# Output projection in tile order with the second norm behind each tile, and the modulation products in 21 of 24 gate steps

### What is the reference?

```
for l in range(DEPTH):                                # DEPTH = 2
    mod_l = silu(c) @ ada_w[l] + ada_b[l]             # six vectors of 1024: shift, scale, gate, twice
    mod_c = silu(c_ctx) @ ada_w[l] + ada_b[l]
    ...
    m = g0 * ya + g1 * yb + g2 * yc                   # gates g are sigmoids of h @ w_in
    x = x + gt1 * (m @ w_out[l])                      # output projection, gated residual
    h2 = modulate(rms_norm(x, norm2_g[l]), sh2, sc2)  # the second norm
    x = x + gt2 * peer_ffn(h2, ...)                   # 128 gathered experts for each token
    (the same for the context tokens in layer 0)
return rms_norm(x, final_g)
```

### Which lines change?

The output projection goes tile by tile (the first two tiles keep their left halves ahead of their right halves), and the norm of a tile follows its right half on every engine; the transposes of tile k-1 stand behind the matmuls of tile k, and those of the last tile at the end. The 80 blocks of modulation products are spread over the first 21 gate steps, and `mod_columns` runs in the 22nd.

```diff
+DOT_STEPS = 3 * KB - 3
...
+        def out_order(l):
+            first = [(0, 0), (1, 0), (0, 1), (1, 1)]
+            return first + [(k, half) for k in range(2, live_tiles(l)) for half in range(2)]
...  TensorE, out_projection
-                for x in range(2 * nt):
-                    half, k = x // nt, x % nt
-                    if k == 0:
+                for x, (k, half) in enumerate(out_order(l)):
+                    if x in (0, 2):
                         pe.wait_ge(s_wo[half], 32 * (l + 1))
...
                     mm.then_inc(g_z, 1)
+                    if half == 1 and k:
+                        if l == 0 and k == 1:
+                            pe.wait_ge(t_row, 1)
+                        turn(2 * l + 1, k - 1, 4, 4)
+                turn(2 * l + 1, live_tiles(l) - 1, 4, 4)
...
                 out_projection(l)
-                norm(2 * l + 1, live_tiles(l))
                 experts(l)
...  ScalarE
-                norm(2 * l + 1, live_tiles(l))
+                for k in range(live_tiles(l)):
+                    root(2 * l + 1, k, slice(k, k + 1))
+                    turned(2 * l + 1, k, 4, 4)
...  VectorE, merge
-                        for j in range(n_lat * e // (3 * KB), n_lat * (e + 1) // (3 * KB)):
+                        for j in range(n_lat * e // DOT_STEPS, min(n_lat, n_lat * (e + 1) // DOT_STEPS)):
                             mod_dots(FIRST + j)
-                if l == 0:
-                    mod_columns()
+                        if e == DOT_STEPS:
+                            mod_columns()
...  VectorE, out_projection
                     if half:
                         dve.wait_ge(g_x, gx_base[l] + x + 1)
                         square(k)
+                        mean_square(slice(k, k + 1))
+                        inverse_root(2 * l + 1, k, slice(k, k + 1))
+                        if k == 0:
+                            dve.wait_ge(n_in[2 * l + 1], 16 * 2 * streams(2 * l + 1, 0))
+                        scale_shift(2 * l + 1, k)
...
-                norm(2 * l + 1, live_tiles(l))
```

More of the change, by code:

```diff
@@ L283, in build @@
         bt_count = lambda l: NT + live_tiles(l)
-        ss_base = [0, 1, 2, 4, 5, 6]
+        ss_base = [0, 1, 1 + NT, 3 + NT, 3 + NT + LT, 4 + NT + LT]
         q_base = [before(l, live_tiles) for l in range(DEPTH + 1)]
@@ L787, in out_projection @@
                 pe.wait_ge(m_m, 2 + 3 * KB * (l + 1))
-                nt = live_tiles(l)
-                for x in range(2 * nt):
-                    half, k = x // nt, x % nt
-                    if k == 0:
+                for x, (k, half) in enumerate(out_order(l)):
+                    if x in (0, 2):
                         pe.wait_ge(s_wo[half], 32 * (l + 1))
```

### Where does the old version spend its time?

How to read it: one execution, slowest core, us unless ns; L and a number is a source line. 1 busy time by engine, 2 the same in 40 slices (tenths; PEclk the granted TensorE clock), 3 DMA queues, 4 the chain that set the end, 5 groups by cost and what they waited for, 6 DMA issues and landing times.

```text
span 5059.1 us, 40815 instructions
## 1 busy us (share of the span) xinstructions
PE 4318.7 (85%) x12169; PEld 2041.5 (40%) x12169; DVE 3303.8 (65%) x8021; ACT 1230.8 (24%) x3178; POOL 1482.3 (29%) x1365
## 2 busy tenths in 40 slices
PE   7979999979888888877799998878978888788876
PEld 3545555434333333333344443545433333333322
DVE  3256464357777777777877774255267777777776
ACT  1245000012222222222222221244112222222221
POOL 0000011014444444444444441000024444444443
PEclk8997999989999999999999999988989999999999
DMA  5110344249999999999999996100359999999998
GB/s 194 52 43 7 113 156 168 95 165 420 417 420 420 406 417 416 412 420 413 406 418 421 421 420 256 59 34 31 130 232 421 420 417 417 415 416 416 410 420 353
DMA packets 231679, 1529.20 MB, mean 302 GB/s; under 512 B 26922, under 2 KB 27690, under 8 KB 63042
## 3 DMA queue, kind: packets, MB, share of 16 engines
q0 software_dynamic: 195872, 1384.26, 66.6%
q1 hardware_dynamic: 35444, 142.68, 7.6%
q10 hardware_dynamic: 176, 0.08, 0.0%
HBM read 1515.30 MB, written 11.62 MB: 302 GB/s over the span
## 4 chain that ended last, share of the span: by engine, by line
PE 45%; DMA 28%; DVE 19%; ACT 4%; issue 3%; POOL 0%; SPq 0%; DVEq 0%; ACTq 0%; POOLq 0%
DMA arena<-in_peer_uv,expert_u 27%; PE PS L838 16%; DVE arena L1426 8%; PE PS L777 5%; PE PS L623 4%; PE PS L640 3%; PE PS L796 3%; PE PS L782 2%; PE PS L810 2%; PE PS L761 2%; PE PS L711 2%; PE PS L701 2%; PE PS L665 1%; PE PS L745 1%; ACT arena L1085 1%
## 5 line engine op out<-in xcount | busy, mean ns | idle before, releaser
L838 PE MATMUL PS<-arena 128*128 128x512 f32 x5120 | 2407.7, 616 | 534.3 <-ACT arena L1085 533.1
L1515 POOL DMA_INDIRECT arena<-in_peer_uv,expert_u x1280 | 1439.1, 1124 | 2660.9 <-PE PS L838 1787.4
L1426 DVE CUSTOM_DVE_ANT_0 arena<-arena,H 128x1024 f32<-128x1024 f32 x1280 | 1544.1, 1224 | 461.7 <-DMA arena<-in_peer_uv,expert_u 443.1
L838 PEld LDWEIGHTS PS<-arena 128*128 128x128 f32 x5120 | 958.3, 195 | 1892.0 <-issue 1126.4
L1080 ACT ACTIVATE arena<-arena 128x2 f32<-128x2 f32 x640 | 130.3, 204 | 2117.3 <-DVE arena L1426 2117.1
L1085 ACT ACTIVATE arena<-ident,arena 128x128 f32<-128x128 f32 x1280 | 444.0, 394 | 146.3 <-DVE arena L1429 145.6
L810 PE MATMUL PS<-arena 128*128 128x512 f32 (+1 forms) x768 | 311.7, 524 | 1.4 <-ACT arena L908 1.4
L1506 POOL DMA_DIRECT2D modb<-in_ada_t x76 | 40.1, 528 | 813.9 <-DVEq L81 813.9
L1429 DVE TENSOR_TENSOR arena<-arena 128x2 f32<-128x2 f32 x640 | 103.4, 162 | 243.7 <-ACT arena L1080 243.7
L810 PEld LDWEIGHTS PS<-arena 128*128 128x128 f32 x768 | 146.8, 192 | 178.0 <-issue 175.0
L623 PE MATMUL PS<-arena 128*128 128x512 f32 (+1 forms) x544 | 197.2, 523 | 12.4 <-DMA arena<-in_w_tok 10.8
(11 more groups left out here) (165 smaller groups left out, 3878.7 us busy)
## 6 DMA issues: line engine op xcount, KB each, us to landing
modb<-in_ada_t POOLq DMA_DIRECT2D x80, 512.0 KB, 4.0
arena<-in_peer_uv,expert_u POOLq DMA_INDIRECT x1280, 13.0
arena<-in_wqs SPq DMA_DIRECT2D x32, 576.0 KB, 8.1
arena<-in_wgb SPq DMA_DIRECT2D x24, 512.0 KB, 10.6
H<-in_wgb SPq DMA_DIRECT2D x4, 2304.0 KB, 9.4
arena<-in_wgb SPq DMA_DIRECT2D x4, 2304.0 KB, 9.1
arena<-in_w_tok SPq DMA_DIRECT2D x4, 2048.0 KB, 13.5
arena<-in_wqk SPq DMA_DIRECT2D x8, 1024.0 KB, 4.9
```

Of the source, the lines that this page charges most:

```text
L838: mm = pe.matmul(PS[:, 2 * e + half, :], diag[:, c % DIAGS, :], UV[:, c % RING, D + half * 512:D + (half + 1) * 512], start=x == 0, stop=x ...
L1426: dve.tensor_tensor_reduce(row, row, H[:, k, :], 1.0, 0.0, ALU.mult, ALU.add, act_in[:, e, s:s + 1]).then_inc(u_dot, 1)
L1515: pool.indirect_dma_start(UV[:, c % RING, :], None, t["peer_uv"][l], bass.IndirectOffsetOnAxis(ap=expert_u[:, n % AHEAD, s:s + 1], axis=0) ...
```

### How fast was the old version?

| what | us |
|---|---|
| time of the kernel, median of 3 runs (5053.57 to 5061.38) | 5056.53 |
| the profiled execution: its own time / its span | 5060.95 / 5059.1 |
| layer 0: last VectorE step of the merge ends, first matmul of the output projection starts | 939.93, 947.77 |
| layer 0: output projection, 947.8 to 1032.0: TensorE busy, VectorE busy | 84.07, 21.41 of 84.20 |
| layer 0: loads of the right half of `w_out` (two of 1024 KB) issued; median time to landing | 939.96; 6.0 |
| layer 0: `gt` rows issued; first gated half tile on VectorE starts, which waited for them | 951.86; 958.05 |
| layer 0: first 32 matmuls of the query projection after the norm, the next 32 | 12.45, 10.34 |
| layer 1: output projection, 3627.7 to 3683.0: TensorE busy, VectorE busy | 55.20, 13.38 of 55.30 |
| expert stage, `DMA arena<-in_peer_uv`: share of the chain that ended last | 27% |

### What happened to the run time?

Run time stayed within half a per cent, down by 0.44%.

The kernel after the change took 5025.25 us in the median of 5 runs (5021.52 to 5042.90), against 5054.43 us before (5 runs, 5049.77 to 5061.38). The ratio is 0.9956, 95% interval 0.9940 to 0.9972, which is 22 us less (14 to 30). The two medians lie 29 us apart; what follows goes by the ratio, which has an interval. The prediction said 18 us less and 5038.5 us, range 5029 to 5048: the gain lies within the interval, the median 4 us under the range.

A forecast was written before the change was run, and what follows sets the result against it. The prediction took the kernel, where changed, as bound by a chain across engines while TensorE idles in three places. Its terms, 7.3 + 1.5 + 6.9 + 3.3 - 1 = 18 us, gave 5038.5 us, range 5029 to 5048.

The forecast's parts named there:

- The end of the merge: Layer 0, last merge addition: products combined two steps earlier let TensorE go on at about 940.2, not 947.5; 7.3 us gained.
- The warmer head of the projection: Start of layer 0's output projection: a shorter pause ahead spares about 1.5 us of slow matmuls.
- The norms: Last projection matmul to query projection: 21.0 and 15.2 us fall to 14.1 and 11.9, gaining 6.9 and 3.3 us.
- The clock behind the pause: Last transposes and first query matmuls may run at the lower clock after a 6 us pause; 1 us taken as lost.
- the forecast of 18 us: Whole kernel: the local gains less the clock loss sum to 18 us and should reach the end; chance of faster 0.86.
- the charge for transposes: Projections: transposes moved between matmuls cost TensorE about 1.1 us a tile, 5.5 us in layer 0 and 3.3 in layer 1.
- The time itself: Whole kernel after the change: 5038.5 us, range 5029 to 5048.
- The strongest way to a slower kernel: Eight inner tiles: each transpose waits some 6 us for its norm, 48 us against 18 gained, 5086 us; slower 0.03.

### Why was the prediction right on the gain, and where it missed?

**The cause.** The gain comes from waits of TensorE that were taken away at three places, and it adds up from them. With the modulation products alone, the turn from merge to output projection in layer 0 fell from 7.84 to 0.22 us. With the tile-by-tile projection and norm alone, projection and norm together fell from 105.13 to 96.22 us in layer 0 and from 70.50 to 65.59 us in layer 1. With the whole change, these three stretches and the first blocks of the query projection behind the two norms are together 19.2 us shorter in its first profile and 20.1 in a second; the times say 22 us (14 to 30) in 5 runs and 17 us (12 to 22) in 12 more. The two parts alone come to 7.2 and 10.1 us; the whole has 2 to 3 us more, 1.5 of it from a projection whose head ran at full clock. The order of the half tiles by itself moved nothing (ratio 1.0001): what counts is that VectorE normalises a tile while TensorE multiplies the next.

**The end of the merge: right.** The prediction had 7.3 us from combining the products two steps earlier, since four blocks of products fit under a 15.5 us step; measured 7.6, and the merge steps stay at 15.48 us. The profile shows this; the times of that part alone, 3 us less (9 less to 3 more), do not show it by themselves.

**The warmer head of the projection: right in size, not certain.** 1.5 us were predicted from the shorter pause. Projection and norm of layer 0 take 94.71 us with the whole change against 96.22 with the old products, so 1.5 us; but with the products alone the stretch was 105.14, no gain, because the first 4 us still ran at a mean granted clock of 0.61 and 0.54 after a pause of the same 2.10 us. The whole change with five unused matmuls added after the projection had the slow head too. A pause of 2.10 us was followed by a fast head in two profiles and by a slow one in two, so that the 1.5 us were gained is luck as far as these runs show.

**The norms: right in mechanism, two terms off.** The prediction left 8.6 us for the last tile's chain and charged 1.1 us of transposes for every other tile (5.5 and 3.3 us), gaining 6.9 and 3.3 us. The chain of the last tile measured 8.6 us in either layer, from the last projection matmul to the first query matmul. But a tile's transposes cost 0.88 us between matmuls, and those of the last tile but one run while VectorE works on the last tile, off the path; so four tiles and two tiles are charged, 3.5 and 1.8 us, and the gains were 8.9 and 4.9 us. From the last projection matmul to the first query matmul the kernel before took 21.0 and 15.3 us, so 21.0 - 8.6 - 3.5 = 8.9, and 15.3 - 8.6 - 1.8 = 4.9.

**The clock behind the pause: mis-sized.** The prediction took 1 us as lost to the lower clock behind the last tile's wait, and this step failed: by the first profile the stretch from the first to the second block of the query projection, which follows the norm, grew by 0.9 us in layer 0 and 2.9 in layer 1, together 3.8; by the second 0.1 and 2.8, together 2.9. What it left out is where the slow stretch falls. In layer 1 the kernel before also lost the clock in its wait for the first normalised tile (6.10 us), and the first transposes behind it took 1.97 us; but the clock was back at 1.00 (2.4 GHz) by the last eight, 1.09 us, and the first 16 query matmuls took 7.13 us. The slow stretch (granted clock 0.50, 1.2 GHz, from 3688.4 to 3695.1 us) fell on the transposes of the tiles in front. After the change TensorE is idle for 5.1 us and only eight transposes, 1.97 us, stand between the wait and those matmuls, which take 10.01 us at a mean granted clock of 0.71 (0.50 from 3649.8 to 3660.0 us). When five unused matmuls were put into that pause, they took 7.13 us again at 1.00. This agrees with the Trainium skill, "TensorE: Matmul & The Clock Gate", section "Part 1: The HAM clock gate", by which the array is gated to half its rate when it has been idle and comes back to full rate only after sustained work. In layer 0 the first query block already ran partly at the lower clock before (12.4 us for its first 32 matmuls, against 10.59 with the pause filled), so it had less to lose.

That the forecast of 18 us comes near the 19.2 and 20.1 us of the stages is in part luck, since two errors nearly cancel: the charge for transposes was 8.8 us and should have been 5.3 (half of the difference is the price of a tile, 1.1 against 0.88 us for eight tiles, half is the tile in either layer that is off the path), and the clock was under-sized by 1.9 to 2.8 us.

**The time itself.** The prediction gave 5038.5 us. The first median, 5025.25 us, lies 4 us below the range of 5029 to 5048; the second, 5042.87, inside it. The prediction worked from one level of the kernel before (5056.53 us). Stages that the change doesn't touch move a run by more than the terms at issue: in the profiled pair they make up 20.2 of the 39.4 us, 13.1 of them ahead of the merge, where the second half of layer 0's attention ran at a mean granted clock of 0.88 instead of 0.81. Whether the unaltered change is more often at the short end there is open: up to the end of layer 0's attention both of its profiles are short (495.0 and 498.5 us against 503.2 to 506.1 in the six others), that of the whole change with five unused matmuls added in the last pause isn't (506.1), and the 12 later runs need no such gain to be explained.

**The strongest way to a slower kernel** was that inner transposes wait for their tile's norm. They do not: in the profiles of the change none of the eight inner tiles' transposes waits, and the second tile of layer 0, for one, is ready some 8 us ahead of its transposes (at 958.3 us against 966.8).

### What carries over to other kernels?

Where a stage ends with a chain over several engines for all tiles, move each tile's chain behind its own matmuls and charge only what stays exposed: the last tile's chain, plus the TensorE work of the tiles before it, less the one that hides in that last chain. Look at what follows the remaining pause: if the slow stretch behind a pause fell on small work that is now moved elsewhere, it falls on the next block of matmuls instead and gives part of the gain back, here 2.9 to 3.8 of 23 us. When a change is worth less than the scatter of the kernel's time, compare stage by stage in the profiles of several kernels that share the stage; most stretches here repeated to 0.1 us while the runs moved by 20. Those behind a pause repeat less well: the head of the projection moved by 1.7 us and the first query block of layer 0 by 0.8 in one and the same code.

### What did the runs show of the hardware that was not expected?

A pause of TensorE of 2.10 us ahead of the output projection of layer 0, the same in four profiles, was followed by full clock in two of them (the whole change, twice: granted clock 1.00, 2.4 GHz, in the first 4 us) and by means of 0.61 and 0.54 in the first two windows of 2 us in one (the modulation products alone), 0.59 and 0.56 in another (the whole change with five unused matmuls added after the projection). The price was 1.7 us: the first two tiles' 64 matmul records took 29.34 us in the last of these against 27.64 with the whole change, the same code up to there. The Trainium skill, "TensorE: Matmul & The Clock Gate", section "Part 1: The HAM clock gate", says that the gate knows only half and full rate, and that its monitor runs free of the kernel, so that the point of change varies between runs. The windows of 2 us here fit with that: 0.50 (1.2 GHz) at the head in the kernel before, 1.00 behind it, and means between them where the change falls within a window.

In the second half of layer 0's attention, where TensorE works in short bursts, the mean granted clock was 0.80 to 0.82 in six profiles and 0.88 and 0.89 in two, both of the unaltered change, over code that is the same up to there. Between 0.81 and 0.88 lie 10 us of kernel time. No run here shows what decides between the two.
